# Order of work changed in seven places of a two-layer hybrid trunk on one core

### Which function is being tuned?

```python
def rms_norm(t, g, eps=NORM_EPS):
    tf = t.astype(F32)
    y = tf * lax.rsqrt(jnp.mean(tf * tf, axis=-1, keepdims=True) + eps)
    return (y * g.astype(F32)).astype(t.dtype)
...
    for l in range(DEPTH):
        h = rms_norm(x, norm_mix_pre[l])
        proj = h @ w_in[l]
...
        y_a = hgrn2_mixer(a_q, a_f, a_i, a_g, lower_bounds[l], hgrn_norm_w[l])
        y_b = dsa_mixer(b_q, b_k, b_v, b_iq, b_ik, b_iw, cos_h, sin_h, cos_i, sin_i)
...
        y_c, v_c = rwkv7_mixer(c_all, rwkv_mu[l], rwkv_w0[l], rwkv_w2[l], rwkv_a0[l], rwkv_a2[l], rwkv_g2[l],
                               rwkv_k_k[l], rwkv_k_a[l], rwkv_r_k[l], rwkv_ln_w[l], rwkv_ln_b[l],
                               v_first, v_gate)
...
        y_d = fox_mixer(d_q, d_k, d_v, d_f, fox_f_bias[l])
        gates = jax.nn.sigmoid(gate_logits.astype(F32)).reshape(B_, T, N_BRANCHES, D_MODEL)
...
        mix = merged.astype(x.dtype) @ w_out[l]
        x = x + rms_norm(mix, norm_mix_post[l])
        hm = rms_norm(x, norm_mlp_pre[l])
        u = jax.nn.relu(hm @ w_up[l])
        x = x + rms_norm(jnp.square(u) @ w_down[l], norm_mlp_post[l])
    return x
```

### What does the change do?

Seven places are changed, each in both layers unless said; no operation on data is added or removed, except that three small VectorE operations lose the waits between them.

- RWKV7, transposes: the first two go to banks 4 and 5 instead of 6 and 7, and so on in turn; TensorE waits for all copies out of the banks before the first pairwise product.
- RWKV7, pairwise products of each chunk of 128 tokens: the groups 0 and 2 now stand together ahead of the dense step `("c_mask", c, 0)`, and group 4 alone behind it. The waits for the previous chunk's output copy and state stand ahead of group 0 instead of group 2.
- HGRN2: VectorE takes the scores of level `lv` ahead of the decay products for the next level.
- Sparse attention, index scores: two buffers instead of four between ScalarE's relu and VectorE's sum; the selection mask of all three blocks is made at once ahead of the attention loop instead of block by block in it.
- Around the end of the sparse attention, ScalarE: the squares of the key and a sigmoid change places, and one sigmoid of the low-rank part is taken later.
- Entry of the MLP (both layers) and of the second layer: `norm_rstd` of the second token half stands after tile 4 of the first half instead of after tile 7.
- Last quarter of the MLP, ScalarE: the square of an output tile stands ahead of the split of a weight chunk.

```diff
@@ -418,7 +418,7 @@
         hid_hi = signal("hidden_hi_ready", 8 * QUARTERS)
-        dve_step = signal("dve_step", 196)
+        dve_step = signal("dve_step", 194)
         act_step = signal("act_step", 9)
@@ -958,12 +958,12 @@
                             for t in range(FT):
-                                ins = pe.transpose(ps[4 + (n_tr + 2) % 4][:, cc * 256 + t * P:cc * 256 + (t + 1) * P],
+                                ins = pe.transpose(ps[4 + n_tr % 4][:, cc * 256 + t * P:cc * 256 + (t + 1) * P],
                                                    S(src)[:, t, (2 * half + cc) * P:(2 * half + cc + 1) * P], C("ident"))
...
                         n_tr += 1
-                pe.wait_ge(*c_tru.at(L, 2))
-                pe.wait_ge(*c_trv.at(L, 2))
+                pe.wait_ge(*c_tru.at(L, 3))
+                pe.wait_ge(*c_trv.at(L, 3))
                 RT, AA, KK, BB = S(6), S(7), S(8), S(5)
@@ -971,15 +971,12 @@
                     for i, ops in ((0, ((BB, AA), (KK, AA))), (2, ((BB, RT), (KK, RT))), (4, ((AA, BB),))):
-                        if i == 2:
+                        if i == 0 and c:
+                            pe.wait_ge(*c_yu.at(L, c))
+                            pe.wait_ge(*c_st.at(L, c + 1))
+                        if i >= 4:
                             dense(("c_mask", c, 0))
-                            if c:
-                                pe.wait_ge(*c_yu.at(L, c))
-                                pe.wait_ge(*c_st.at(L, c + 1))
-                            else:
-                                pe.wait_ge(*c_tru.at(L, 3))
-                                pe.wait_ge(*c_trv.at(L, 3))
-                        if i == 4:
                             pe.wait_ge(*c_mu.at(L, 6 * c + 2))
@@ -1075,6 +1072,7 @@
                 pe.wait_ge(*c_yu.at(L, NT))
+                pe.wait_ge(*c_st.at(L, NT + 1))
                 for t in range(FT):
@@ -1382,10 +1380,8 @@
                         lora_taken(1, 5)
-                        for t in range(FT):
-                            fn(S(5, t), S(13, t), ACT.Square, scale=pcol("kk", t)).then_inc(*c_sq.up())
                         attn_out(which, NT - 1)
-                        lora_taken(2, 6)
+                        fn(S(15, 0)[64:128, :], S(15, 0)[64:128, :], ACT.Sigmoid)
                     take_steps(REACH[("bd"[which] + "_att", 15, 1)])
@@ -1487,19 +1483,22 @@
                         act.wait_ge(*b_ix.at(L, n_ix + 1))
-                        if n_ix >= 4:
-                            act.wait_ge(*b_acc.at(L, n_ix - 3))
-                        fn(S(3 - n_ix % 4 // 2, n_ix % 2)[:, 0:n], ps[4 + j % 4][:, 0:n], ACT.Relu).then_inc(*b_relu.up())
+                        if n_ix >= 2:
+                            act.wait_ge(*b_acc.at(L, n_ix - 1))
+                        fn(S(3, n_ix % 2)[:, 0:n], ps[4 + j % 4][:, 0:n], ACT.Relu).then_inc(*b_relu.up())
                         n_ix += 1
+                lora_taken(2, 6)
                 lora_taken(3, 4)
...
                     fn(S(11, 0)[0:32, :], ps[5][0:32, :], ACT.Copy).then_inc(*c_vhc.up())
+                for t in range(FT):
+                    fn(S(5, t), S(13, t), ACT.Square, scale=pcol("kk", t)).then_inc(*c_sq.up())
                 for t in range(FT) if L else ():
@@ -1510,7 +1509,6 @@
                 ins.then_inc(*c_kf.up())
-                fn(S(15, 0)[64:128, :], S(15, 0)[64:128, :], ACT.Sigmoid)
                 act.preload_act_table(ACT.Ln)
@@ -1529,7 +1527,7 @@
                     act.wait_ge(*c_tr.at(L, n_tr + 1))
-                    fn(tmf[n_tr // 2][:, 0:T], ps[4 + (n_tr + 2) % 4][:, :], ACT.Copy).then_inc(*c_tru.up())
+                    fn(tmf[n_tr // 2][:, 0:T], ps[4 + n_tr % 4][:, :], ACT.Copy).then_inc(*c_tru.up())
                 take(("c_prep", 1))
@@ -1635,8 +1633,9 @@
                 out_taken(7, 1)
-                enter_mlp(0, 4, KT)
+                enter_mlp(0, 4, 5)
                 norm_rstd(3, 3, 0, HALF[1], bias=C("eps", n=1))
+                enter_mlp(0, 5, KT)
                 enter_mlp(1, 0, KT)
@@ -1680,9 +1679,9 @@
                 for j in range(13):
-                    split_ahead(0, last, j, 1)
                     if j > 8:
                         square(j - 9)
+                    split_ahead(0, last, j, 1)
                     if 5 <= j < 9 and more:
@@ -1704,9 +1703,10 @@
                 if more:
-                    enter_next(0, 4, KT)
+                    enter_next(0, 4, 5)
                 norm_rstd(6, 5, 4, HALF[1])
                 if more:
+                    enter_next(0, 5, KT)
                     enter_next(1, 0, KT)
@@ -1977,8 +1977,6 @@
                 for lv in range(1, 8):
-                    if lv < 7:
-                        decayed(lv)
                     for c in range(NT):
@@ -1986,6 +1984,8 @@
                                             .rearrange("p (h b) n -> p h b n", h=H)).then_inc(*a_sc_used.up())
+                    if lv < 7:
+                        decayed(lv)
                     if lv < 6:
@@ -2045,7 +2045,7 @@
                         dve.wait_ge(*b_relu.at(L, n_ix + 1))
-                        r9 = S(3 - n_ix % 4 // 2, n_ix % 2)[:, 0:n]
+                        r9 = S(3, n_ix % 2)[:, 0:n]
                         if j == 0:
@@ -2083,8 +2083,6 @@
                         buf = S(6 + i % 4 // 2, i % 2)[:, 0:n]
-                        if which == 0 and b and h == 0:
-                            chosen(b)
                         dve.wait_ge(*at_lg.at(L, base + i + 1))
@@ -2139,10 +2137,11 @@
                     probs(3)
-                def chosen(b):
-                    link(ts(scores(b), scores(b), -2e38, NEG, ALU.is_gt, MUL))
+                    for b in range(1, NT):
+                        n = (b + 1) * P
+                        sc = scores(b)
+                        ins = ts(sc, sc, -2e38, NEG, ALU.is_gt, MUL)
+                    link(ins)
@@ -2197,7 +2196,7 @@
                     dve.wait_ge(*c_tr.at(L, n_tr + 1))
-                    dve.tensor_copy(slab[:, (1, 2, 4)[n_tr // 2], T:2 * T], ps[4 + (n_tr + 2) % 4][:, :]).then_inc(*c_trv.up())
+                    dve.tensor_copy(slab[:, (1, 2, 4)[n_tr // 2], T:2 * T], ps[4 + n_tr % 4][:, :]).then_inc(*c_trv.up())
                 dve.tensor_copy(heads(X_), over_heads(C("ident")))
```

### What did one profiled run look like?

One profiled execution on the slowest core, in us unless ns is written; L12 is line 12 of the kernel. 1 busy time (PEld: TensorE's weight loads), 2 busy tenths in 40 slices (PEclk: granted clock), 3 DMA queues, 4 the chain that ended last, 5 costly groups with the idle time before them and its releaser, 6 DMA issues.

```text
span 1992.2 us, 31546 instructions
## 1 busy us (share of the span) xinstructions
PE 1953.2 (98%) x12436; PEld 1570.8 (79%) x12436; DVE 985.0 (49%) x1823; ACT 811.0 (41%) x1371; POOL 963.8 (48%) x1195
## 2 busy tenths in 40 slices
PE   8999999999999999999999999999999999999997
PEld 7876867777779888888998777577787798888887
DVE  7928986323434522224587479753234344223144
ACT  6534365235536322223464344632255362222223
POOL 3444525215476555557634444261154755655573
PEclk9999999999999999999999999999999999999999
DMA  5121311112232142222212122111121321332322
GB/s 194 64 86 64 97 51 54 41 36 64 64 127 86 49 152 96 95 95 95 96 36 99 62 76 85 43 54 33 35 75 63 116 85 64 106 98 99 99 96 75
DMA packets 52840, 159.68 MB, mean 80 GB/s; under 512 B 5216, under 2 KB 17632, under 8 KB 52448
## 3 DMA queue, kind: packets, MB, share of 16 engines
q1 hardware_dynamic: 51552, 154.95, 23.5%
q10 hardware_dynamic: 1152, 2.86, 0.4%
HBM read 155.69 MB, written 2.10 MB: 79 GB/s over the span
## 4 chain that ended last, share of the span: by engine, by line
PE 80%; DVE 11%; ACT 3%; POOL 3%; issue 2%; DMA 0%; DVEq 0%; SPq 0%; ACTq 0%
PE bank L642 23%; PE bank L644 21%; PE bank L643 21%; PE bank L1008 3%; POOL w_lo L1719 2%; PE bank L988 1%; PE bank L781 1%; PE bank L752 1%; DVE slab L1903 1%; DVE tmp L1819 1%; DVE slab L2063 1%; POOL wx_lo L1719 1%; POOL slab L1740 1%; PE bank L843 1%; DVE slab L2061 0%
## 5 line engine op out<-in xcount | busy, mean ns | idle before, releaser
L1719 POOL TENSOR_TENSOR w_lo<-w_raw,w_hi 128x256 fp32r<-128x256 f32 x1072 | 826.6, 804 | 996.8 <-ACT w_hi L1253 695.6
L642 PE MATMUL bank<-hn_hi,w_hi 128*128 128x512 f32 x1248 | 516.6, 414 | 2.2 <-POOL w_lo L1719 2.2
L644 PE MATMUL bank<-hn_hi,w_lo 128*128 128x512 f32 x1248 | 487.5, 391 | 0.0
L643 PE MATMUL bank<-hn_lo,w_hi 128*128 128x512 f32 x1248 | 487.1, 390 | 0.0
L1654 ACT ACTIVATE w_hi<-w_raw 128x1024 fp32r<-128x1024 f32 x120 | 127.3, 1061 | 400.8 <-DMA w_raw<-wrest 400.8
L642 PE MATMUL bank<-u_hi,w_hi 128*128 128x512 f32 (+1 forms) x800 | 287.1, 359 | 1.5 <-DVE u_lo L1883 1.1
L642 PEld LDWEIGHTS bank<-hn_hi,w_hi 128*128 128x128 f32 x1248 | 234.2, 188 | 66.6 <-issue 17.6
L643 PE MATMUL bank<-u_lo,w_hi 128*128 128x512 f32 (+1 forms) x800 | 284.2, 355 | 0.0
L644 PE MATMUL bank<-u_hi,w_lo 128*128 128x512 f32 (+1 forms) x800 | 284.2, 355 | 0.0
L644 PEld LDWEIGHTS bank<-hn_hi,w_lo 128*128 128x128 f32 x1248 | 234.3, 188 | 50.4
L643 PEld LDWEIGHTS bank<-hn_lo,w_hi 128*128 128x128 f32 x1248 | 234.9, 188 | 42.4 <-issue 3.4
(11 more groups left out here) (367 smaller groups left out, 2916.6 us busy)
## 6 DMA issues: line engine op xcount, KB each, us to landing
w_raw<-wrest SPq DMA_DIRECT2D x136, 512.0 KB, 3.4
w_raw<-wmerge SPq DMA_DIRECT2D x80, 512.0 KB, 3.5
w_raw<-wproj SPq DMA_DIRECT2D x52, 512.0 KB, 3.5
wx_raw<-wproj SPq DMA_DIRECT2D x4, 512.0 KB, 4.7
wy_raw<-wproj SPq DMA_DIRECT2D x4, 512.0 KB, 8.0
slab<-rope ACTq DMA_DIRECT2D x2, 1024.0 KB, 6.2
wx_raw<-wrest SPq DMA_DIRECT2D x4, 512.0 KB, 5.0
wy_raw<-wrest SPq DMA_DIRECT2D x4, 512.0 KB, 4.9
```

Source lines behind the costliest of these rows:

```text
L642: mm(o_, stat[0], mov[0], start=first, stop=False)
L643: mm(o_, stat[0], mov[1], start=False, stop=False)
L644: return mm(o_, stat[1], mov[0], start=False, stop=last)
L1719: ins = pool.tensor_tensor(wchunk(1, s_)[:, cs], wload(s_)[:, cs], wchunk(0, s_)[:, cs].bitcast(f32), SUB)
```

### What were the times without the change?

| | |
|---|---|
| time, median of 3 runs | 1994.32 us (1994.04 to 1996.38) |
| profiled execution, its time | 1994.04 us |
| its span | 1992.2 us |
| PE busy | 1953.2 us (98%) |
| DVE busy | 985.0 us (49%) |
| ACT busy | 811.0 us (41%) |
| POOL busy | 963.8 us (48%) |
| granted TensorE clock, mean | 0.998 of full |

### What was expected?

The prediction took TensorE to bound the kernel, busy for 1953.2 of 1992.2 us. It summed 1994.3 + 7.5 (entries) - 1.5 (pairwise products) = 2000.3 us, with a range of 1996.0 to 2004.0 us.

### Faster or slower?

Slower: a run takes 0.67% more time than it did.

The changed kernel takes 2009.15 us (2008.12 to 2010.12, 4 runs) against 1995.35 us (1994.04 to 1997.67, 4 runs) before: 13.8 us more, a ratio of 1.0067 (95% interval 1.005 to 1.0086). The forecast was slower, but by 6 us and with a range that ended at 2004.0 us.

The account below looks back on a forecast made before the run.

Parts of the forecast that it names:

- The stops at the three entries: Two MLP entries and layer 2's: TensorE stops at tile 5 for about 2.1 us each, 6 to 10 us together.
- if the first table load also waited: At each entry: a stop of about 3.4 us if the first 1.28 us table load waits for the sum too.
- Nothing is given back: At the entries: no stop is made up later, since the second half did not hold TensorE up before; 0 us returned.
- TensorE's own work does not change: Whole kernel: TensorE's work stays the same, so the time moves only by waits it gains or loses.
- The prediction's 7.5 us for the entries: Three entries together: 7.5 us added in the sum, from a range of 6 to 10 us.
- The sign of the mixers: RWKV7's pairwise products: most of 5.4 us of mask waits go, earlier waits cost about half back; 1.5 us gained.
- Places taken as too far from TensorE to matter: Most moved operations: they lie behind several dense steps and should not show; no size given.
- a little gain from them was forecast: Sparse attention's selection mask: a little gain, named only in the faster case of about 1991 us.

### Why was the prediction wrong in size, though not in direction?

The main cause of the 13.8 us is the place of the norm's factor for the second token half, at the entries of both MLPs and of layer 2. With only that moved, the kernel before went from 1997.2 to 2005.1 us; with only that put back, the changed kernel went from 2009.15 us to 2001.2 us, measured at another time: 7.9 us in both comparisons. By the shift of the matmuls (the start of each less its start in the kernel before) it is 8.2 us in the traces of the changed kernel and of the one with only the factor moved. The prediction had this part near its size. It missed the total because it forecast a gain of 1.5 us in the mixers, where the runs lost 3.6 us, and put nothing down for the last quarter of the MLP, which cost 2.1 us.

**The stops at the three entries: right.** The prediction followed the chain from TensorE's sum of squares through the logarithm, the table load, the exponential and tile 5's two parts, and gave 2.1 us of stop at each entry, or 3.4 us if the first table load also waited (its own times, 1632.3 less 1630.3, give 2.0 us). The trace shows waits of 1.8, 1.8 and 1.7 us, which move the matmuls by 1.95 us each. At layer 1's MLP entry the first load ran from 641.65 us while the sum was still under way, and the logarithm began when the sum ended (643.75 us). The second load is bare: 1.28 us (644.24 to 645.52), and the exponential begins at 645.53. The Trainium skill, ScalarE: Activation LUTs, section "What ACT_TABLE_LOAD costs", gives about 1283 ns for the load and about 1380 ns more for a drain. The trace agrees with the first and shows no drain between the load and the next activation.

**"Nothing is given back" was nearly right.** At the entry of layer 2, 0.85 us came back; at the MLP entries nothing did.

**The clock behind a stop was missing from the sum.** The prediction took it that TensorE's own work does not change, so that only waits count. But TensorE's busy time grew by 5.5 us with the same 12436 matmuls. Behind the stops at both MLP entries the granted clock fell to its half level for 3.4 us, which costs 1.6 us each time, nearly as much as the stop itself. Added up: stops 3 x 1.95, half clock 2 x 1.6, less 0.85 given back, is 8.2 us. The prediction's 7.5 us for the entries was close to that by luck: it lies inside a range of 6 to 10 us whose upper end rested on a table load that turned out hidden, no step of the prediction picks it out of that range, and the clock that fills the gap was not thought of. The Trainium skill, TensorE: Matmul & The Clock Gate, section "What's actually happening", says that a gate sets TensorE's clock by how busy it has been, to 1.2 or 2.4 GHz. The drops right behind the two MLP stops (granted clock 0.71 and 0.57 of full in a window of 4 us) agree with it; an equal stop at the entry of layer 2 was followed by none.

**The sign of the mixers was wrong, and this is the step that failed most.** The prediction took 1.5 us off for RWKV7's pairwise products: masks without a gap, less about half for the earlier waits for the state and the transposes. With all changes of the mixers alone the kernel before became 2.7 us slower instead (3.8 us by the shift). The masks' waits fell as forecast, from 5.4 to 1.1 us. But the moved waits came to more than that: 1.8 us for all copies of the transposes before the first product, 1.8 us for the previous chunk's state, and 2.1 us for the last state ahead of the mean's matmuls, twice 1.1 us at a place that the prediction left out altogether. ScalarE's squares of the key, which now come later, add a wait of 0.8 us in layer 1. By the shift RWKV7 costs 2.1 us over the two layers, 0.6 of it from those squares. The waits on freshly made values now stand behind one dense step (0.68 us) or none, while VectorE still has two small pairs of operations (0.35 and 0.42 us) to do before the state is there.

**Places taken as too far from TensorE to matter did show.** The prediction held that most of the moved operations lie behind several dense steps, and did not say which. In the index scores of the sparse attention, two buffers for the relu instead of four raise TensorE's wait on it from 0.4 to 1.7 us, and the matmuls shift by 0.8 us in each layer. In HGRN2, TensorE waits 2.8 us for the decay products that now come behind the scores, but waits of 1.1 us per layer on GpSimd's split vanish, and a shift of 0.5 us is left. The selection masks made together raise a wait on the masked logits from 0.8 to 2.7 us, while the waits on the attention's low part fall from 3.6 to 1.1 us, and 0.5 us are gained there; a little gain from them was forecast. None of these three was changed alone, so their sizes rest on the place in the trace at which the shift moves.

**The last quarter of the MLP was left out.** Squaring an output tile ahead of splitting a weight chunk makes the chunk's high part late; GpSimd then idles for 2.84 us before the low part, and TensorE, in the changed kernel, waits 1.7 us for it until 984 us. That one swap alone gave the kernel before a wait of 1.8 us and a shift of 2.1 to 2.3 us. A swap of two operations on ScalarE looks free in a stage in which ScalarE is idle most of the time, but the square waits for VectorE's sum (7.25 us here), and everything queued behind it waits as well.

The sum of the parts by the shift, entries 8.2, mixers 3.6 and last quarter 2.1, is 13.9 us; the medians stand 13.8 us apart. The profiled executions differ by 15.4 us, as that of the changed kernel has a third stretch of half clock, 1.6 us, near 1494 us. Such a stretch stands at the same place of the program in three other profiles too, also in the one with only the entry of layer 2 changed, so it is not put down to the change. These stretches, none to three in a profiled execution, make the medians of single small changes uncertain by 1 to 2 us. (The kernel before itself ranged from 1994.25 to 1997.77 us.) Why the clock fell after a stop of 1.95 us at the MLP entries but not after an equal one at the entry of layer 2, nor after a shorter one (1.6 us) at the MLP entries, stays open.

### What carries over to other kernels?

Where one engine fills nearly the whole span, judge a reordering by the new waits in each in-order queue: an operation that waits, put ahead of one that did not, lends its wait to everything behind it. Here a norm's factor put ahead of three tiles, and a square put ahead of a weight's split, cost about 2 us at each place where TensorE had no slack. Price such a stop on TensorE not only by its length but also by the clock behind it, and look for a table load between two functions before a short scalar computation is moved into a tight chain.

### What did the runs show of the hardware?

- A stop in an otherwise dense stream of matmuls, which moved them by 1.95 us, was followed by 3.4 us at half clock at both MLP entries (granted clock 0.71 and 0.87 in two windows of 4 us), in which matmuls started 0.21 us apart instead of 0.12; it lost 1.6 us more. It was so in both traces with these stops. An equal stop at the entry of layer 2 and stops of 1.6 us at the MLP entries were not followed by it.
- Single stretches of 3.4 us at half clock also fall where TensorE has no new stop, and they recur at the same places of the program: on the time of the kernel before, near 496 us in three of the eight profiled executions, near 1047 us in two and near 1484 us in four. Each delayed the matmuls by 1.6 us; where a wait in HGRN2 came soon behind, all of it (at 62.8 us) or 1.2 us of it (near 1047 us) was made up. What sets them off is not shown.
- The load of the table for a logarithm runs ahead of the logarithm's own wait: it began at 641.65 us, 2.1 us before the activation that needed it, and cost nothing; queued behind ScalarE's other work (with the factor after tile 6) it cost its 1.28 us in full.
